# A 17-buffer ring for gathered expert rows, with a smaller descriptor memory

**Trace summary.** How to read it: one execution, slowest core, us unless ns; L and a number is a source line. 1 busy time by engine, 2 the same in 40 slices (tenths; PEclk the granted TensorE clock), 3 DMA queues, 4 the chain that set the end, 5 groups by cost and what they waited for, 6 DMA issues and landing times.

```text
span 3952.0 us, 25937 instructions
## 1 busy us (share of the span) xinstructions
PE 2511.7 (64%) x8260; PEld 1524.1 (39%) x8260; DVE 2985.4 (76%) x5309; ACT 440.2 (11%) x884; POOL 2475.0 (63%) x2057
## 2 busy tenths in 40 slices
PE   8978001797589647776679647776679631254586
PEld 7846001575246216653345226653345210011132
DVE  5333887867967999977788989978787988778754
ACT  1011000101111011010111011010111011000011
POOL 0000487447865776767775786767775778877773
PEclk9979555898699978887799977887789965576798
DMA  4403499699998999999998999999998998999995
GB/s 156 154 30 109 161 328 336 230 349 373 339 403 291 353 360 363 357 364 336 357 405 324 342 365 351 360 370 338 358 404 319 342 374 307 324 405 407 399 361 218
DMA packets 392681, 1266.93 MB, mean 321 GB/s; under 512 B 40657, under 2 KB 42081, under 8 KB 392033
## 3 DMA queue, kind: packets, MB, share of 16 engines
q0 software_dynamic: 294912, 1073.87, 72.9%
q1 hardware_dynamic: 97632, 191.42, 13.2%
HBM read 1263.05 MB, written 2.10 MB: 320 GB/s over the span
## 4 chain that ended last, share of the span: by engine, by line
PE 31%; POOL 30%; DVE 18%; issue 9%; DMA 9%; ACT 2%; SPq 1%; POOLq 0%; DVEq 0%; ACTq 0%
POOL ring L573 30%; PE pp L1345 10%; PE pv L1276 7%; DMA ring<-in_peer_v_dram,idx_c 5%; PE pp L1437 5%; DVE ring L847 5%; PE pp L1469 4%; DVE h L855 2%; DMA ring<-in_peer_u_dram,idx_c 1%; DMA wbuf<-in_w_out_dram 1%; DVE etmp L907 1%; DVE arena L991 1%; PE pp L1502 1%; PE pp L1328 1%; DVE arena L1173 1%
## 5 line engine op out<-in xcount | busy, mean ns | idle before, releaser
L573 POOL DMA_INDIRECT ring<-in_peer_u_dram,idx_c x1024 | 1333.3, 1302 | 977.6 <-DVE idx_c L889 441.4
L1276 PE MATMUL pv<-ring,diag 128*128 128x512 f32 x1792 | 1022.8, 707 | 732.3 <-DMA ring<-in_peer_v_dram,idx_c 618.9
L573 POOL DMA_INDIRECT ring<-in_peer_v_dram,idx_c x1024 | 1140.5, 1114 | 450.5 <-issue 289.4
L847 DVE SCALAR_TENSOR_TENSOR ring<-ring,xf 128x1024 f32<-128x1024 f32 x1024 | 1220.6, 1224 | 184.9 <-DMA ring<-in_peer_u_dram,idx_c 179.5
L1276 PEld LDWEIGHTS pv<-ring,diag 128*128 128x128 f32 x1792 | 361.9, 217 | 1312.7 <-DMA ring<-in_peer_v_dram,idx_c 603.9
L855 DVE SCALAR_TENSOR_TENSOR h<-ring,gl,h 128x1024 f32<-128x1024 f32 x576 | 739.6, 1284 | 128.2 <-DMA ring<-in_peer_v_dram,idx_c 103.8
L1345 PE MATMUL pp<-xnT,wbuf 128*128 128x256 f32 x2816 | 637.2, 388 | 52.1 <-DVE arena L1008 36.1
L1345 PEld LDWEIGHTS pp<-xnT,wbuf 128*128 128x128 f32 x2816 | 550.3, 196 | 150.7 <-issue 37.1
L1291 PE MATMUL pp<-ident,arena 128*128 128x128 f32 x160 | 35.5, 414 | 382.6 <-DVE arena L900 382.5
L1437 PE MATMUL pp<-wbuf,arena 128*128 128x512 f32 x512 | 229.3, 606 | 7.5 <-DMA wbuf<-in_w_out_dram 6.0
L1469 PE MATMUL pp<-xnT,wbuf 128*128 128x256 f32 x1024 | 228.7, 379 | 3.3 <-ACT xnT L629 3.3
(11 more groups left out here) (209 smaller groups left out, 1965.4 us busy)
## 6 DMA issues: line engine op xcount, KB each, us to landing
wbuf<-in_w_in_dram SPq DMA_DIRECT2D x44, 2048.0 KB, 13.9
wbuf<-in_w_out_dram SPq DMA_DIRECT2D x16, 2048.0 KB, 14.7
wbuf<-in_peer_wq_dram SPq DMA_DIRECT2D x16, 2048.0 KB, 18.5
ring<-in_peer_u_dram,idx_c POOLq DMA_INDIRECT x1024, 6.5
ring<-in_peer_v_dram,idx_c POOLq DMA_INDIRECT x1024, 6.4
wbuf<-in_w_ple_gate_dram SPq DMA_DIRECT2D x6, 2048.0 KB, 23.2
arena<-in_peer_keys_dram SPq DMA_DIRECT2D x4, 1024.0 KB, 21.2
h<-in_x_dram SPq DMA_DIRECT2D x1, 2048.0 KB, 7.8
```

The lines of the kernel that those rows point to most:

```text
L573: g.indirect_dma_start(out=ring[:, slot % RING, :], out_offset=None, in_=u_rows if who == "u" else v_rows, in_offset=bass.IndirectOffsetOn ...
L847: v.scalar_tensor_tensor(out=ring[:, slot % RING, :], in0=ring[:, slot % RING, :], scalar=1.0, in1=xf[:, b, :], op0=ALU.mult, op1=ALU.mult ...
L1276: mm = t.matmul(pv[:, n * NW:(n + 1) * NW], diag[:, q % 2, j, :], ring[:, slot % RING, n * NW:(n + 1) * NW], start=first, stop=last)
```

**Old kernel.**

| | before |
|---|---|
| time, median of 3 runs | 3951.54 us (3933.53 to 3953.45) |
| profiled execution: time / span | 3953.73 us / 3952.0 us |
| GpSimd busy | 2475.0 us (63%) |
| VectorE busy | 2985.4 us (76%) |
| TensorE matmuls busy | 2511.7 us (64%) |
| granted TensorE clock, mean | 0.807 |
| read from HBM | 1263.05 MB, 320 GB/s over the span |
| software DMA queue (the gathers) | 1073.87 MB, 72.9% of 16 engines' span |
| hardware DMA queue (the weights) | 191.42 MB, 13.2% |

**Computes.**

```python
def block(xb):                                # 128 tokens
    ...
    ue = jnp.take(u, eidx, axis=0)            # (128 tokens, 128 slots, 1024)
    ve = jnp.take(v, eidx, axis=0)
    act = jax.nn.gelu(jnp.einsum('tkd,td->tk', ue, xb))
    return jnp.einsum('tk,tkd->td', (gate * act).astype(xb.dtype), ve)
```

**Modification.** The ring gets 17 buffers of 4 KB a partition in place of 14, which is 12 KB more. The memory that holds the descriptors of GpSimd's DMAs shrinks from its default of 16 KB a partition to 4 KB, which frees 12 KB. Slot numbers, semaphores of the buffers and the distance at which a gather waits follow from RING; the order of the gathers, the schedule and the arithmetic are as before.

```diff
-    RING = 14
+    RING = 17
...
-    nc = _bacc.Bacc("TRN2", target_bir_lowering=False, num_devices=1)
+    nc = _bacc.Bacc("TRN2", target_bir_lowering=False, num_devices=1, dynamic_dma_scratch_size=4096)
```

**Predicted.** The prediction took the supply of gathers, in turns with the engines using them, to bound the expert rows. Three more rows, up to 5 us a stop over 35 stops, gave 175 us at most; a third, about 55 us, gave 3897 us, 3835 to 3960.

**Outcome.** New time over old: 0.9959, so close to no change.

| | before | after |
|---|---|---|
| median, 20 runs of each | 3944.9 us (3928.17 to 3966.67) | 3929.95 us (3904.98 to 3955.09) |
| ratio | | 0.9959, 95% interval 0.9941 to 0.9976 |
| profiled execution: time / span | 3953.73 / 3952.0 us | 3929.22 / 3927.5 us |
| GpSimd busy | 2475.0 us | 2459.8 us |
| VectorE busy | 2985.4 us | 2986.6 us |

The kernel is faster by 0.41%, 15 us of the medians. The instructions of every engine are the same in number and order; only buffers and waits moved.

What follows compares the result with a forecast made beforehand.

Steps and rivals of the forecast that it cites:

- Time lost in the full ring can't be made up later: GpSimd idle 396 us because the ring was full; afterwards it issues at its own pace and cannot catch up.
- It lets GpSimd run three rows further ahead in each such stop: At each full-ring stop, GpSimd issues three more gathers at 1.67 us each, worth up to 5 us a stop.
- The sum: VectorE's u products: 35 stops x 5 us, 175 us at most; a third taken, about 55 us saved.
- GpSimd's gathers are 30% of the chain that ended last and DMA another 9%: In the chain that ended last, these shares mean the other engines wait for the next row for long stretches.
- The chances: Faster by over 0.5% 0.62, within 0.5% 0.28, slower by over 0.5% 0.10.
- The smaller descriptor memory should cost nothing: GpSimd's gathers land 6.5 us after issue, about four issue periods, so few have live descriptors at once; no cost.
- If the DMA engines are the true limit, nothing is gained: DMA engines busy 0.98 at 363 GB/s from 1800 to 2100 us; running ahead might only lengthen their queue.
- Weight loads delayed by a deeper queue of gathers: On the shared DMA engines, a way to a slower kernel: some 35 us lost, 3985 us; slower by over 0.5% 0.10.

**Why the prediction was wrong: right mechanism, a missing term at the turn ends.**

The main cause of the small outcome: the three buffers shorten GpSimd's stops inside the turns, but at the three places where one turn of 512 rows follows another they lengthen them, because each turn starts again at buffer 0 and 512 = 30 x 17 + 2. There GpSimd may run only two rows ahead, where the ring of 14 allowed eight (512 = 36 x 14 + 8). The stops at the three turn ends grew from 25.0 to 54.0 us; the forecast put nothing down for this. With the buffer numbers running on over the turns and nothing else changed, the same 17 buffers took 3898.29 us, 31.7 us less than the changed kernel, 0.9871 (0.9838 to 0.9905) of the kernel before where the change gave 0.9959 (0.9941 to 0.9976).

Not all of the shortfall is that cause. The same renumbering took 14 buffers with the small memory from 3954.07 to 3933.05 us (1.0028 to 0.9983), so restarting costs a ring of 14 some time too. The ratios give an estimate of the parts. With numbers that run on, three buffers are worth 1.12%, 44 us (0.9983 - 0.9871), where the forecast had 55. With numbers that restart they are worth 0.69% (1.0028 - 0.9959), so restarting takes 17 us of the 44 back. The small memory stands for another 0.28%, 11 us, which is not clear of scatter. That leaves 16 us: of the 39 us that are missing, 17 are the restarts, 11 a sum that was too large and 11, if they are real, the memory. The 17 us are about as large as the scatter of that difference; clear of it is that the changed kernel loses some 32 us by restarting.

- "Time lost in the full ring can't be made up later": right in the main. Over five kernels with 11 to 17 buffers, stops from 500.4 down to 347.7 us went with times from 4028.85 down to 3898.29 us. It is not one for one: letting the numbers run on took 53 us of stops from the turn ends of the ring of 17 and 32 us from its time.
- "It lets GpSimd run three rows further ahead in each such stop", the step from which the whole gain is counted: this is the step that failed. It took the depth of the ring for the lead at every gather. At a turn's start the lead is the rest of 512 by the depth, and it fell from eight to two. The change's own lines don't show this; the line that restarts the numbers in each turn does, with the division done.
- The sum, 35 stops behind VectorE's u products at up to 5 us each, 175 us at the most, and a third of it, 55 us: the time came down by 15 us. Those stops fell from 215.2 us (35) to 171.9 us (24), 43 us. All stops inside the turns fell from 403.3 - 25.0 = 378.3 to 386.5 - 54.0 = 332.5 us, 46 us (with the one gap of each kernel that the waits list without a releaser: 6.9 us inside a turn before, 6.2 us at a turn end after); the turn ends took 29 us of that back. So a term was missing, and the other was too large: even without the restarts, three buffers gave 35 us (3933.05 - 3898.29; 44 us by the ratios). The fraction of a third had no row behind it, and that it came this near is in part luck. So is it that 17 buffers with numbers that run on took 3898.29 us, close to the forecast's 3897: their 46 us below the kernel before (3944.06 us beside it) also hold what restarting cost the ring of 14.
- "GpSimd's gathers are 30% of the chain that ended last and DMA another 9%", read as waiting for the next row: of the 9%, the gathers' landings are 6%, and the rest are other loads. The argument doesn't hang on it.
- The chances: a gain of over 0.5% was held the likeliest, at 0.62, and 0.41% came, which had 0.28. The time lies inside the range of 3835 to 3960 us, which also holds "no change".
- "The smaller descriptor memory should cost nothing": neither shown nor refuted. With the small memory and 14 buffers the kernel took 1.0028 (0.9999 to 1.0058) of the time before, with gathers as long as before on GpSimd (1293 and 1113 ns against 1302 and 1114). The queue's 294,912 packets are 9 for each of 2048 gathers and 16 DMA engines, and a ring of 17 buffers never has more than 17 gathers unlanded. The Trainium skill, "DMA: Bandwidth & Descriptors", section "Terms", gives a descriptor 16 bytes, and its section "SWDGE vs HWDGE vs iDMA" puts the rings into groups of 16 partitions; an estimate by that page of the Trainium skill, with a partition for each engine's ring and a descriptor for each packet, is 4096 / 16 = 256 descriptors a ring, room for 28 gathers of 9. The trace agrees as far as it goes: with 14 buffers and the small memory every idle time over 0.35 us before a gather, after the first, ends with the use of a row of the ring.
- "If the DMA engines are the true limit, nothing is gained": refuted for the kernel as a whole, as the same bytes were moved in 3898.29 us.
- Weight loads delayed by a deeper queue of gathers, the way to a slower kernel: real, and small. The output weights landed later (18.9 us in place of 14.7, medians), and the matmuls that use them waited 8.3 us in place of 6.0 over the whole span. All waits of TensorE's matmuls for loads other than gathers grew from 143 to 157 us, and to 170 us with 17 buffers and numbers that run on. How much of these 13 to 27 us the kernel's time holds is not shown.
- A rival formed after the result, that VectorE's own work hides the earlier rows, found no support: with half of the columns of VectorE's v adds left out, three buffers still gave only 0.5%. The intervals leave room for 0.1 to 0.9%, an estimate.

**What to carry to other kernels.**

A ring that restarts its numbers at each pass has its full depth only inside a pass; at the seam the lead is the number of rows modulo the depth, or the whole depth where it divides. Before a ring is deepened, do that division, or let the numbers run on. And when a deeper buffer moves the time little, set the producer's stops side by side by place and not by total: here a total of 403 against 387 us hid a gain of 46 and a loss of 29.

**What the runs showed of the hardware.**

How long GpSimd takes to issue a gather goes with what VectorE does meanwhile. Counted in the trace of before, by the VectorE instructions that overlap the first 934 ns of each gather: 198 gathers with VectorE idle took 941 ns in the mean, 50 beside a reciprocal 940 ns, 296 beside the adds of v rows (L855) 1125 ns, 495 beside back-to-back u products (L847) 1547 ns, and 66 beside a TENSOR_TENSOR 1565 ns. The Trainium skill, "SBUF — State Buffer", section "SBUF: two separate sides", tells of a pair of ports that VectorE and GpSimd share and hold for a whole instruction. The longer issues beside these two-input instructions fit that; the cause was not tried here, and why the adds lengthen an issue less than the products is open.

A DMA share of 0.98 was not a limit: in the stretch from 1800 to 2100 us it stood beside 363 GB/s before, 368 after and 369 with 17 buffers whose numbers run on. The kernel before itself moved 404 GB/s over another 300 us:

```profile
3450.00:3750.00 300.00, 149.79 (x196) 48.35 (x194) 231.53 (x291) 16.22 (x51) 229.91 (x231) 0.68 1.02 404
```
